# Context token scales at the PSUM exit, and context slabs from slab 8 on, in a hybrid decoder step on 8 cores

### What is the reference?

```python
def rmsnorm(x, g):
    return x * rsqrt(mean(x * x, -1) + 1e-6) * g

h = rmsnorm(x, g_pre_mix)                     # D_MODEL 2048
q_f, k_f, v_f, f, q_d, k_d, v_d = split(h @ w_in)   # 8 fox heads; 3 groups x 4 dilated heads, 128 wide
o_fox = softmax(q_f k_f^T / sqrt(128) + forget bias, causal) v_f        # prompt: 256 keys; sample: 2048 paged + 8
o_dil = merge over g of softmax(q_d k_d[strided window g]^T / sqrt(128) + rel_bias_g) v_d
                                              # (window, dilation) = (128,1), (512,4), (2048,16)
gates = sigmoid(h @ w_gate + b_gate)          # 2 x 2048
m = (gates[:2048] * (o_fox @ w_o_fox) + gates[2048:] * (o_dil @ w_o_dil)) @ w_out
x1 = x + rmsnorm(m, g_post_mix)
h2 = rmsnorm(x1, g_pre_ffn)
y = x1 + rmsnorm((silu(h2 @ w_g) * (h2 @ w_u)) @ w_down, g_post_ffn)    # D_FF 5632
# returned too: k, v and log f of all tokens, the shifted windows
```

### What does the change do?

- `x_ctx` is loaded in two halves, one slab earlier; the norm weight alone is folded into the split (ScalarE makes the high part, VectorE the low part), and the token's scale `rs_ctx` multiplies the heads as they are copied out of PSUM, all four heads on VectorE (before: two on ScalarE, two on VectorE). The forget logits are scaled in the same way.
- The `dk 1` and `dv 1` panels multiply 32 context tokens (`h_band`) in the rows 64 to 95 of their own bank, where before 64 tokens used two further banks; the other 32 keys come from the core's own rows.
- The light and heavy panels are ordered anew: no separate first 16 slabs, heavy slabs from slab 8 on, `dk 0` ahead of `fk 1`.
- The sums of seven gate panels stay in SBUF (`gsum`), with one bias load; before, six were stored to DRAM and read back, with a bias load each.
- `g_post` and `g_postf` are loaded as one row each, spread over 40 rows by a matmul with ones, and multiplied by VectorE; before, each was loaded as 40 rows and multiplied mostly by GpSimd.
- The split of a slab is placed after the jobs of a step on ScalarE and VectorE, not ahead of them.

```diff
-EARLY = [("fq", 0), ("fq", 1), ("dk", 1), ("dv", 1)]
-LIGHT = [("dq", 0), ("dk", 2), ("dv", 2), ("dq", 1), ("dq", 2)] + [("gate", j) for j in range(8)]
-HEAVY = [("fk", 0), ("fk", 1), ("dk", 0), ("fv", 0), ("fv", 1), ("dv", 0)]
+LIGHT = [("fq", 0), ("fq", 1), ("dk", 1), ("dv", 1), ("dq", 0), ("dk", 2), ("dv", 2), ("dq", 1), ("dq", 2)] + [("gate", j) for j in range(8)]
+HEAVY = [("fk", 0), ("dk", 0), ("fk", 1), ("fv", 0), ("fv", 1), ("dv", 0)]
...
-MIX = {0: "LLLL", 1: "LHLLL", 2: "LLHLLH", 3: "LHLHLLH"}
-HEAVY_SLABS = (3, 2, 2, 2, 2, 2, 2, 2, 2, 2, 2, 1, 0)
+MIX = {0: "LLLL", 1: "LLLLH", 2: "LLHLLH"}
+HEAVY_SLABS = (0, 1, 2, 2, 2, 2, 2, 2, 1, 2, 1, 2, 2, 1, 2, 0, 0)
...
-    return slabs(EARLY) + mixed + slabs(LATE)
+    return mixed + slabs(LATE)
...
-                if s == 2:
-                    sp.dma_start(x_ctx[:].rearrange("p k t -> p (k t)"), I["x_ctx"]).then_inc(xc_ld, 16)
+                if s == 1:
+                    for n, k in enumerate(HALVES):
+                        sp.dma_start(x_ctx[:, k].rearrange("p k t -> p (k t)"), I["x_ctx"][:, k.start * XC:k.stop * XC]).then_inc(xc_ld[n], 16)
...
+                if s == 10:
+
+                    sp.wait_ge(hown_ok, 1)
+                    bias = I["b_gate"][:, 0:SUMS * W].partition_broadcast(N).rearrange("p o n -> p (o n)")
+                    sp.dma_start(gsum[LO:NS].rearrange("p j n -> p (j n)"), bias).then_inc(bias_ld, 16)
...
-                if s in to_bias:
-                    gate_bias(to_bias[s])
...
-                if s == S_Y + 2:
-                    for n in range(2):
-                        sp.wait_ge(nat_out[n], 16 * stored_before(len(NAT) + (len(NAT) + n) % 2))
-                    sp.dma_start(gates[:, 0:SUMS * W], gates_d[:, 0:SUMS * W]).then_inc(gate_ld, 16)
-                if s == S_OUT + 9:
-                    for to, name in ((x_own, "x_own"), (g_post, "g_post"), (g_postf, "g_postf")):
-                        src = I[name] if name == "x_own" else I[name].partition_broadcast(N).rearrange("p o n -> p (o n)")
-                        for rows in (slice(0, OWN), slice(OWN, N)):
-                            sp.dma_start(to[rows], src[rows]).then_inc(late_ld[1], 16)
+                if s == S_LATE + 2:
+                    for rows in (slice(0, OWN), slice(OWN, N)):
+                        sp.dma_start(x_own[rows], I["x_own"][rows]).then_inc(late_ld[1], 16)
+                    sp.dma_start(g_post[0:1], I["g_post"]).then_inc(late_ld[1], 16)
+                    sp.dma_start(g_postf[0:1], I["g_postf"]).then_inc(late_ld[1], 16)
...
+                        if p in CLSP:
+
+                            mm(ps[0:N, b_, :], st[:, k, :], w[:, 2 * u + i, :], start=k == 0, stop=k == KT - 1)
+                            ins = mm(ps[LO:LO + OWN, b_, :], h_band[:, k, :], w[:, 2 * u + i, :], start=k == 0, stop=k == KT - 1)
...
-                        for i in range(2):
-                            k = SK * part + 2 * u + i
-                            ins = mm(ps[CLS * i:CLS * i + CLS, 2 + n % 2, :], h_cls[:, k, :], w[:, 2 * u + i, :], start=k < 2, stop=k >= KT - 2)
...
+            def spread(n):
+
+                pe.wait_ge(late_ld[1], 64)
+                if n >= 2:
+                    pe.wait_ge(times_g, n - 1)
+                row = (g_post, g_postf)[n // 4]
+                mm(ps[0:N, B_S + n % 2, :], ones[0:1, 0:N], row[0:1, W * (n % 4):W * (n % 4) + W], start=True, stop=True).then_inc(spread_ok, 1)
...
+                    for k in range(half.start, half.stop):
+                        copy(h_ctx_hi[:, k, :], x_ctx[:, k, :], gcols[:, 0, k:k + 1]).then_inc(hctx_hi_ok, 1)
...
+                    for k in range(half.start, half.stop):
+                        ins = dve.scalar_tensor_tensor(out=h_ctx_lo[:, k, :], in0=x_ctx[:, k, :], scalar=gcols[:, 0, k:k + 1],
+                                                       in1=h_ctx_hi[:, k, :].bitcast(F32), op0=ALU.mult, op1=ALU.subtract)
...
-                    for h in (2, 3):
-                        ins = dve.tensor_copy(head_rows(p)[:, h, :], ps[:, head_banks(p)[h], 0:XC])
-                    ins.then_inc(nat_done, 1)
+                    dve.wait_ge(rel_st, 16 * NG)
+                    banks = head_banks(p)
+                    scales = rs_ctx[:].unsqueeze(1).broadcast_to([P, 3, XC])
+                    dve.tensor_tensor(head_rows(p)[:, 0:3, :], ps[:, banks[0]:banks[0] + 3, 0:XC], scales, ALU.mult)
+                    dve.tensor_tensor(head_rows(p)[:, 3, :], ps[:, banks[3], 0:XC], rs_ctx[:], ALU.mult).then_inc(nat_done, 1)
...
+                if s + 2 < SLABS:
+                    split(s + 2)
```

More of the change, by code:

```diff
@@ L38 @@
 NS = LO + N
-CLS = SEQ // 4
-XA = N + CLS
+BAND = DT + SEQ // 2
 XC = DT + SEQ
@@ L162 @@
 BANK = {}
-for n, panel in enumerate(EARLY):
-    BANK[panel] = (n + 1) % 2
-BANK.update({panel: 0 for panel in LIGHT})
+BANK.update({panel: n == 0 for n, panel in enumerate(LIGHT)})
 BANK.update({panel: 1 for panel in HEAVY})
@@ L172 @@
 CTXK = [p for p in CTX if PANELS[p][0] in ("fk", "dk")]
+LO_READ = [p for p in range(len(PANELS)) if p not in CTX + CLSP]
 QK = [p for p, (k, j) in enumerate(PANELS) if k in ("fq", "dq", "fk", "dk") and p not in CTX]
 KV = [p for p, (k, j) in enumerate(PANELS) if k in ("fk", "dk", "fv", "dv")]
[L175 to L178, removed]
+NAT = sorted(QK)
+STORED = [p for p in NAT if p in KV]
+SUMS = 7
 RAW1, RAW2, HI1 = 6, 15, 4
@@ L234 @@
 PRE = [[] for _ in range(SLABS + 1)]
+S_LOGS = 12
 def plan():
     for n in range(REL_ROUNDS):
[L239 to L243, removed]
+        JOBS[5 + n].append(("rel", n))
+    JOBS[8].append(("lfp", 0))
+    JOBS[10].append(("lfa", 0))
+    JOBS[S_LOGS].append(("lf", 0))
+    JOBS[S_LOGS + 1].append(("lft", 0))
     for p, panel in enumerate(PANELS):
@@ L253, in plan @@
                 JOBS[e + 2].append(("wturn", p))
-        if panel == ("dv", 2):
+        if panel in (("dv", 1), ("dv", 2)):
             JOBS[e + 1].append(("vrows", p))
@@ L259, in plan @@
             JOBS[e + 3].append(("own", p))
[L260 to L263, removed]
+        if kind == "out":
+            JOBS[e - 1].append(("spread", j))
+            if j < 3:
+                JOBS[e + 1].append(("msq", j))
+        if kind == "down":
+            JOBS[e - 1].append(("spread", 4 + j))
+            if j < 3:
+                JOBS[e + 1].append(("fsq", j))
         if kind == "y":
@@ L417, in build @@
         x_a = sb("x_a", [P, KT, N], F32, Q0 + 17280)
-        tmp = sb("tmp", [P, W], F32, Q0 + 21632)
-        U0 = Q0 + 23680
+        gsum = sb("gsum", [P, SUMS, W], F32, Q0 + 7040)
+        rs_ctx = sb("rs_ctx", [P, XC], F32, Q0 + 21632)
+        tmp = sb("tmp", [P, W], F32, Q0 + 22688)
+        U0 = Q0 + 24736
         kv = [sb(f"kv{i}", [P, HF * HD], F32, at) for i, at in enumerate((U0, U0 + 4096, U0 + 8192, U0 + 12288, A0 + 8448, A0 + 12544))]
@@ L425, in build @@
         sq_own = sb("sq_own", [P, KT, N], F32, U0)
-        rel1 = sb("rel1", [HG, sum(SEG[1])], F32, U0 + 8192)
+        rel1 = sb("rel1", [HG, sum(SEG[1])], F32, U0 + 8448)
+        sq_ctx = [sb(f"sq_ctx{n}", [P, KT // 2, XC], F32, at) for n, at in enumerate((HI0, U0))]
         rv_ctx = sb("rv_ctx", [P, 2, XC], F32, U0 + 16384)
-        sums_ctx = sb("sums_ctx", [P, 2, XC], F32, U0 + 18496)
+        sums_ctx = sb("sums_ctx", [P, XC], F32, U0 + 18496)
         suffix = sb("suffix", [P, 2, HF, 2 * NPG], F32, U0 + 20608)
@@ L447, in build @@
         bfb = sb("bfb", [P, 8], F32, U0 + 42400 + 1216)
[L448 to L451, removed]
+        rs = sb("rs", [P, N], F32, U0 + 42400)
+        rv = sb("rv", [P, N], F32, U0 + 42816)
+        rt = sb("rt", [P, N], F32, Q0 + 5760)
         Z0 = A0
@@ L460, in build @@
         raw_at += [HI0, HI0 + 8192] + [U0 + 8192 * i for i in range(5)] + [Z0 + 30080, Z0 + 30080 + 8192]
-        assert len(raw_at) == RAW2 and Z0 + 30080 + 2 * 8192 <= Q0 + 21632
+        assert len(raw_at) == RAW2 and Z0 + 30080 + 2 * 8192 <= Q0 + 22688
         raw = [sb(f"raw{i}", [P, SK, W], F32, o) for i, o in enumerate(raw_at)]
@@ L536, in in_order, with lo_count @@
             return group.index(p)
+        def lo_count(p):
+            return sum(q <= p for q in LO_READ)
         def score_count(n):
@@ L582, in heads_free, with nat_stored @@
                 eng.wait_ge(full["B"], ORD["B", ("wturn", last)] + 1)
[L584 to L589, removed]
+        def nat_stored(eng):
+            for n in range(2):
+                eng.wait_ge(nat_out[n], 16 * stored_before(len(NAT) + (len(NAT) + n) % 2))
         block = ctx.enter_context(nc.Block())
@@ L618, in store @@
                     sp.dma_start(O["kv_own"][in_order(p, KV)], v_own[:, h * HD:h * HD + W]).then_inc(own_out, 16)
[L620 to L629, removed]
             def load(s):
@@ L736, in load_unit @@
                     pool.dma_start(kv[slot][:, 0:heads * HD], src).then_inc(kv_ld[slot], 16)
[L739 to L744, removed]
+            pool.wait_ge(sumc_ok, 1)
             load_unit(0, 0)
```

(156 more changed lines are left out.)

125 lines of the change are left out of this document (50 added, 75 removed).

### What does the profiler show before the change?

How to read it: one execution, slowest core, us unless ns; L and a number is a source line. 1 busy time by engine, 2 the same in 40 slices (tenths; PEclk the granted TensorE clock), 3 DMA queues, 4 the chain that set the end, 5 groups by cost and what they waited for, 6 DMA issues and landing times.

```text
span 998.9 us, 10521 instructions; the slowest of 8 cores (972.9 to 998.9 us)
## 1 busy us (share of the span) xinstructions
PE 740.6 (74%) x4484; PEld 339.2 (34%) x4484; DVE 206.0 (21%) x292; ACT 167.7 (17%) x268; POOL 110.4 (11%) x128
## 2 busy tenths in 40 slices
PE   2699799999989897895766566666666666666664
PEld 0124676776676565563211121111111111111110
DVE  2732333224243222220111021111111111000001
ACT  0512222123232221220211121000000000000010
POOL 2731031003401022000040100000000000000000
PEclk9779788888999898999899689999999999999999
DMA  9999587986999999999899999999999999999994
GB/s 280 335 265 332 155 280 234 302 264 232 267 332 301 324 303 312 318 324 323 296 336 336 284 339 333 343 333 342 336 339 336 335 344 331 345 336 339 337 338 177
DMA packets 49416, 307.66 MB, mean 308 GB/s; under 512 B 7269, under 2 KB 7509, under 8 KB 16533
## 3 DMA queue, kind: packets, MB, share of 16 engines
q1 hardware_dynamic: 38650, 271.23, 81.6%
q0 software_dynamic: 8160, 24.84, 8.5%
q10 hardware_dynamic: 2560, 10.91, 3.4%
HBM read 298.52 MB, written 12.63 MB: 311 GB/s over the span
## 4 chain that ended last, share of the span: by engine, by line
DMA 63%; PE 29%; DVE 2%; ACT 2%; POOL 2%; issue 1%; SPq 1%; DVEq 0%; ACTq 0%
DMA raw<-in_w 53%; PE ps L890 10%; PE ps L875 4%; DMA kv<-in_cache_fox_v,idx 3%; PE ps L877 3%; PE ps L876 3%; DMA x_ctx<-in_x_ctx 2%; DMA gates<-in_b_gate 2%; DMA kv<-in_win_k 2%; PE ps L899 1%; PE ps L993 1%; PE ps L997 1%; PE ps L1013 1%; DMA out_kv_own<-v_own 1%; DVE sums_ctx L1546 1%
## 5 line engine op out<-in xcount | busy, mean ns | idle before, releaser
L890 PE MATMUL ps<-raw,m_st 128*40 128x512 f32 x832 | 207.1, 623 | 114.4 <-DMA raw<-in_w 111.6
L890 PE MATMUL ps<-raw,h_own 128*40 128x512 f32 x544 | 153.9, 693 | 32.6 <-DMA raw<-in_w 14.7
L890 PEld LDWEIGHTS ps<-raw,m_st 128*40 128x40 f32 x832 | 46.8, 120 | 264.6 <-DMA raw<-in_w 135.9
L890 PE MATMUL ps<-raw,hid_st 128*40 128x512 f32 x352 | 85.9, 610 | 48.1 <-DMA raw<-in_w 46.7
L875 PE MATMUL ps<-h_ctx_hi,hi 128*128 128x264 f32 x384 | 117.5, 306 | 0.0
L877 PE MATMUL ps<-h_ctx_hi,lo 128*128 128x264 f32 x384 | 114.8, 299 | 0.0
L876 PE MATMUL ps<-h_ctx_lo,hi 128*128 128x264 f32 x384 | 114.7, 299 | 0.0
L875 PEld LDWEIGHTS ps<-h_ctx_hi,hi 128*128 128x128 f32 x384 | 79.4, 207 | 4.1 <-issue 4.1
L876 PEld LDWEIGHTS ps<-h_ctx_lo,hi 128*128 128x128 f32 x384 | 79.6, 207 | 0.0
L877 PEld LDWEIGHTS ps<-h_ctx_hi,lo 128*128 128x128 f32 x384 | 79.3, 206 | 0.0
L1520 DVE TENSOR_TENSOR lo<-raw,hi 128x1024 fp32r<-128x1024 f32 x48 | 56.6, 1220 | 83.3 <-ACT hi L1220 83.3
(11 more groups left out here) (284 smaller groups left out, 552.7 us busy)
## 6 DMA issues: line engine op xcount, KB each, us to landing
raw<-in_w SPq DMA_DIRECT2D x252, 1024.0 KB, 32.5
kv<-in_win_k POOLq DMA_DIRECT2D x6, 512.0 KB, 18.8
kv<-in_win_v POOLq DMA_DIRECT2D x6, 512.0 KB, 13.2
out_win_k<-kv ACTq DMA_DIRECT2D x6, 448.0 KB, 9.7
out_win_v<-kv ACTq DMA_DIRECT2D x6, 448.0 KB, 10.8
x_ctx<-in_x_ctx SPq DMA_DIRECT2D x1, 2112.0 KB, 21.5
out_win_k<-in_win_k ACTq DMA_DIRECT2D x4, 512.0 KB, 10.0
out_win_v<-in_win_v ACTq DMA_DIRECT2D x4, 512.0 KB, 8.3
```

Of the source, the lines that this page charges most:

```text
L890: ins = mm(ps[LO * i:LO * i + N, b_, :], st[:, k, :], w[:, 2 * u + i, :], start=k < k0 + 2, stop=k >= k1 - 2)
```

### How long did it take before?

| what | value |
|---|---|
| median of 3 timed runs | 974.76 us (974.03 to 978.19) |
| profiled execution, span of its slowest core | 998.9 us |
| spans of the 8 cores in it | 972.9 to 998.9 us |
| PE busy | 740.6 us (74%) |
| DVE, ACT, POOL busy | 206.0, 167.7, 110.4 us |
| DMA moved | 307.66 MB, mean 308 GB/s |
| share of the chain of waits on DMA, on PE | 63%, 29% |

### Did it help?

Change in run time: +3.4%.

The changed kernel took 1009.40 us (median of 4 runs, 1007.26 to 1010.22); the ratio to the kernel before is 1.0336, with a 95% interval of 1.0305 to 1.0367. That is about 33 us slower. In some executions of a kernel the cores of one die or both show a lower granted clock and the time is some 2% longer, and the profiled execution of the kernel before is such a one (998.9 us; cores 0 and 1 at 0.919 and 0.925, core 2 at 0.956 with 977.8 us), so ratios and times here are of executions without it, the length of the change is taken from the ratio, and the two traces are used to see where things stand, not to subtract their spans.

The account below looks back on a forecast made before the run. It took the first half as bound by TensorE and DMA in turn, the second by DMA alone. Gains of 5 + 2 + 2, about 9 us, gave 966 us, range 951 to 979 us.

Parts of the forecast that it names:

- less traffic: Six gate-bias blocks no longer stored and reloaded, norm weights fetched as one row: 1.6 MB saved, about 5 us.
- the gate reload: Reloaded gates held TensorE for 13.8 us, but DMA was still 0.89 busy around it, so only 2 us was credited.
- the new order of slabs: At most three more context slabs ahead of the middle of the projections; a net gain of about 2 us.
- 22.1 us of waiting for weights: TensorE's waits in the first half, cited as DMA waits in the early part, where up to 20 us of work enters.
- the middle TensorE's: At 225 to 250 us TensorE was read as the bound, busy 25.00 us while DMA falls to 0.67.
- way to end slower: Early context slabs push all that follows back by two slabs, 13 us, with DMA idle; less 5 us of bytes, about 983 us.
- the stall at 100 to 125 us: Where first context slabs meet the forget gates; thinning the crowd can recover up to half of 12 us DMA idle.

### Why was the prediction wrong?

The prediction added up three gains, 5 us for less traffic, 2 us for the gate reload and 2 us for the new order of slabs, and expected 966 us. The kernel took 1009 us.

**The main cause, which the prediction did not have.** In the two panels `dk 1` and `dv 1`, the change put a stationary operand of 32 columns (32 context tokens, the "band") beside one of 40 (the own tokens), in the same bank, at rows 64 and 0. The prediction's sum has no term for the band at all: this is the step that failed. Two products that had run side by side (0.86 us for four records) then ran one after the other (0.98 us for two). Over the 32 k-tiles that is 62.7 us in place of 27.5 us. Widening the band operand from 32 to 40 columns, and nothing else, took the kernel from a ratio of 1.0336 to 0.9983, 34 us. Putting 32 columns beside 64 in 12 pairs of the kernel before took a pair from 0.86 to 1.83 us and the products with context tokens from 16.9 to 28.1 us busy, though they did less work. The Trainium skill, on the page "TensorEngine Tiling (Array Packing)", Tiling Modes, says that "Mode switching requires drain", and lists arrays of 128x64 and of 128x32 as modes of their own. The traces fit this: 40-wide pairs directly behind 64-wide ones show no such cost (0.86 us each), while a change to or from 32 columns costs 0.11 to 0.13 us besides the lost overlap (1.83 less twice 0.86; 0.98 or 0.99 less 0.86). That a width of 32 picks one mode and a width of 40 or 64 the other is an inference from these numbers.

**Why it cost its full length.** The prediction took TensorE's 22.1 us of waiting for weights in the first half as room for more work. But 13.7 of the 22.1 us lie before 60 us, ahead of the added work, and TensorE was busy for 24.5 of 25 us at 75 to 100 us in the kernel before, and DMA for 0.99 of it: both were full. Another 35 us on TensorE kept the six slab buffers occupied (the queue of weight loads waited 73.0 us for these eight slabs in place of 32.7 us), and on core 2 DMA idled for 52 us between 75 and 175 us after, 13 us before. From 500 to 950 us DMA is at 0.99 to 1.00 in both kernels, so idle DMA time in the first part is not made up there.

**Where it was read.** The prediction called the middle TensorE's, from a stretch at 225 to 250 us with TensorE busy for 25.00 us and DMA at 0.67. That was core 0 at a granted clock of 0.81. On core 3 of the same execution, at 1.00, TensorE was busy for 23.93 us there and DMA was at 0.98.

**The order of the slabs.** The prediction took moving three context slabs forward as worth 2 us; it weighed the push against the idle time it hoped to recover. Measured with everything else equal, the new order costs 1.0%, 10 us, with the band 40 wide (968 us with the old order, ratio 0.9882 against 0.9983); with the band 32 wide the ratios are 1.0236 with the old order and 1.0336 with the new one. The sign of this term was wrong. The prediction's way to end slower was that early context slabs push all that follows back while DMA idles, 13 us. That fits what was measured, 10 us slower with DMA idle for 17 in place of 8 us between 75 and 175 us, but it is a third of the loss, and what in the new order makes DMA idle was not isolated. That the stall at 100 to 125 us would thin out was wrong too: between 75 and 125 us DMA was at 0.79 and 0.83 before (cores 2 and 3) and at 0.70 and 0.68 in the kernel with the band 40 wide and the new order.

**The bytes and the gate reload.** The prediction gave 5 us to 1.6 MB less traffic and 2 us to the wait for reloaded gates. The profile has 306.03 MB after, 307.66 before, which is the 1.6 MB, and the 13.8 us wait is gone. All that is left of the change once the band is 40 wide and the old order is back took 0.9882 of the time before, 11.5 us less. In that sum are also the scaling at the PSUM exit, the earlier load of the context, the band itself in place of 64 tokens, the later place of the split and the norm weights on VectorE. So this side together was right in its sign; how much of the 11.5 us is the bytes' or the gates', and whether 5 and 2 us were right, wasn't measured.

### What carries over to other kernels?

Where a kernel lives on two narrow products that share the array, the width of the stationary operand is part of the schedule: give partners the same width, as 40 and 40 or 64 and 64 here, if need be by filling with columns that nobody reads (8 unused columns were worth 34 us here). To see it, compare the busy time of a group with its count times its mean: 64 x 606 ns is 38.8 us, and busy was 16.9 us when paired and 33.5 us when not. And count a stretch where both DMA and TensorE are full as bound by both: at 75 to 100 us they were busy for 0.99 and for 24.5 of 25 us, and 35 us more of TensorE time cost 34 us. Read such stretches on a core whose granted clock is not lowered.

### What was not expected of the hardware?

- A product of fewer columns was slower than one of more: 32 columns beside 40 took 0.98 us for each product, 40 beside 40 took 0.85 us for two.
- The boundary lies between 32 and 40 columns: pairs of 40 and pairs of 64 columns follow each other at 0.86 us per pair, 64 beside 32 takes 1.83 us. No run has 40 beside 64 in one pair, nor 32 beside 32.
